# A hybrid retention and state space layer on 8 cores: the states' share of the outputs computed tokens-first and scaled on VectorE, with the forward walk inside the chunks

## The chip, the cores and the metric

The kernel runs on 8 cores of one Trainium2 chip. Each core computes one batch element; nothing is exchanged between cores. The metric is the time of the slowest core in microseconds (us). The five engines of a core are TensorE (PE in the profile; its weight loads are PEld), VectorE (DVE), ScalarE (ACT), GpSimd (POOL) and SyncE (SP, which only issues transfers here).

## What is computed

The layer projects 256 context tokens and 2048 latent tokens (1024 channels) into two branches, retention and state space, and merges them. The change is in the state space branch. It has 8 groups of 4 heads of 64 channels with a state of 128, and it runs once forward and once backward over the tokens. Per chunk of tokens (the kernel's chunks are 128 long):

```python
scores = einsum('bcign,bcjgn->bcijg', qc, kc)                  # C_i . B_j
y_intra = einsum('bcijgr,bcjgrp->bcigrp', scores * decay, vc)
y_inter = einsum('bign,bgrpn->bigrp', q_ch, s) * exp(a_ch)     # the states' share of the output
s_new = exp(a_ch[:, -1]) * s + einsum('bjgn,bjgrp->bgrpn', k_ch, to_end * v_ch)
...
ys = y_ssd + D * x_ssd;  ys = ys * silu(z);  ys = ys * rsqrt(mean(ys * ys) + EPS)   # per group
```

The channels x, B (`k`) and C (`q`) come out of a projection, a centred convolution of 5 taps and a silu.

## The kernel before

The program runs in stages: norms and modulation, retention (`stage_r`), step sizes and decays (`stage_p`), state space (`stage_s`), output projections (`stage_o`). Each engine's list is written out by hand in `on_pe`, `on_act`, `on_dve`, `on_pool`, `on_sp`; an engine works its list strictly in order, and `wait_ge(*ct.at(name, ...))` names what a step waits for.

`stage_s` loops over groups G = -1 to 7. Within a group there are 16 **slots** c, one per chunk of 128 tokens, and after them, between groups, the **walk** of the states over 17 tiles. Interleaved with the slots of group G is the preparation of group G+1: four projections k = 0 to 3 (B, x, x, C; `project`, L1073, weights `wxS` loaded by POOL's queue), copied by ScalarE into `raw` (L1225), convolved by VectorE in 5 `tap` steps (L1326 the first, L1329 the others, one f32 tile `acc`), and passed through silu into `BT`, `xsT`, `CT` by ScalarE (`conv`, L1236 and L1239). Slots 4k to 4k+3 hold the taps of projection k. The gate z (`z_unit`, L1082, silu at L1246) is projected in slots 7, 11, 15 and behind them.

A slot c of group G does the following. PE: the exponents of chunk c+1 (`exponents`, L1095 and L1097, banks 0 and 1), its scores (`scores`, L1108, bank 4 or 5), every second slot a sum of squares (`squares`, L1115), the outputs of chunk c (`outputs`, L1134 to L1139: skip, masked scores `Ms`, and the states `S_st` against the scaled `Cs`), then projections. ScalarE: the exponentials of c+1 into `Dec` (`decays`, L1212), in even slots the inverse root of the group norm (`root`, L1262 and L1264), copies, in odd slots `square` (L1254), and in slots 3, 7, 11 the silu of a convolution. Exp and silu need different tables, so ACT_TABLE_LOAD stands at each change. VectorE: `masked` (L1339: scores times `Dec` into `Ms`), a tap or two, in odd slots `gated` (L1351: outputs times z), in even slots `finish` (L1358: times the root). POOL: `scaled_c` (L1418: `CT` times exp(a), with exp(a) repeated over all partitions in `ecb`, fetched by a transfer of 512 KB per chunk from `ec_scr`). `stage_p` stores `ec_scr` with 16 transfers (L821).

The walk of group G+1 transposes x and B into tokens-first tiles `XB` (L1153, copied at L1269), weights them on POOL (`xw`, L1443), multiplies on PE (L1162 forward, L1163 backward, banks 0 and 1), and updates both directions together on VectorE (`chain`: L1370 decays the 128x512 state, L1374 adds); ScalarE stores each state in `S_st` (L1273). Five projections of the group after next stand in it. Banks 6 and 7 are used in turn by a list of `units` (projections, z, squares): a unit waits until the unit two ahead of it is read out (`freed`).

## Time and profile before

| | before |
|---|---|
| three runs, median (lowest to highest) | 2732.2 us (2647.56 to 2775.9) |
| the profiled execution | 2648.02 us |
| its span (slowest core; the others from 2633.3) | 2647.0 us |
| PE busy | 1972.5 us (75%) |
| DVE busy | 1342.3 us (51%) |
| ACT busy | 1056.9 us (40%) |
| POOL busy | 868.7 us (33%) |
| clock granted to PE, slowest core, share of full | 0.848 |

The span runs from the first to the last instruction. Busy times are sums over the whole span and its stages. A row of the trace names line, engine and operation, then what is written and read; "idle before" is how long the engine waited and for whom. `stage_s` lies between about 860 and 2180 us; from slot 0 of one group to slot 0 of the next it takes about 159 us.

### The profile page before, as it was taken

What the parts mean: (1) busy time and instruction counts of PE and PEld (TensorE: products, weight loads), DVE (VectorE), ACT (ScalarE), POOL (GpSimd) and SP (SyncE); (2) the same over time, 40 slices, a digit from 0 to 9 for tenths busy, and PEclk for the clock granted to TensorE, in tenths of its full rate; (3) what the DMA queues carried; (4) which work ended last, traced back from release to release, by engine and by line L of the source; (5) the groups of instructions that cost most, each with busy time, mean ns of one, the idle gap of its engine ahead of it and who ended that gap; (6) DMA issues with size and microseconds to landing.
All of it is one profiled execution on the core that took longest, in us unless ns stands there. A gap on an engine that the chain in (4) does not pass through costs nothing.

```text
span 2647.0 us, 36557 instructions; the slowest of 8 cores (2633.3 to 2647.0 us)
## 1 busy us (share of the span) xinstructions
PE 1972.5 (75%) x11555; PEld 1011.4 (38%) x11744; DVE 1342.3 (51%) x1499; ACT 1056.9 (40%) x1758; POOL 868.7 (33%) x744
## 2 busy tenths in 40 slices
PE   7729989989883467667586776867667564999996
PEld 7614444444432223333343333333333231444442
DVE  0263545555553457668585766757668540111125
ACT  0124445353534235545454454545445432232213
POOL 0002333333331134353543535344353540001224
PEclk9759999999997778778787787868778666999999
DMA  4371113030102404324042441414323147256233
GB/s 147 119 172 28 21 23 54 17 56 21 29 25 49 64 4 96 74 57 102 31 102 52 79 92 31 108 33 97 74 53 92 35 115 202 62 113 165 64 135 120
DMA packets 181435, 199.44 MB, mean 75 GB/s; under 512 B 42322, under 2 KB 155986, under 8 KB 180819
## 3 DMA queue, kind: packets, MB, share of 16 engines
q1 hardware_dynamic: 112610, 165.50, 20.8%
q0 software_dynamic: 68640, 31.59, 10.2%
q8 instruction: 101, 1.65, 0.3%
q14 instruction: 84, 0.69, 0.1%
HBM read 201.38 MB, written 27.27 MB: 86 GB/s over the span
## 4 chain that ended last, share of the span: by engine, by line
PE 50%; issue 13%; DVE 13%; ACT 9%; DMA 6%; POOL 6%; SPq 1%; DVEq 1%; POOLq 0%; ACTq 0%
PE ps_all L1073 7%; PE ps_all L1554 7%; PE ps_all L380 5%; PE ps_all L369 4%; DVE s_acc L1329 4%; PE ps_all L1546 3%; POOL s_xw L1443 3%; PE ps_all L1082 3%; PE ps_all L196 2%; PE ps_all L1097 2%; DMA s_wst<-w_ret_o 2%; PE ps_all L1095 2%; DVE s_T L1370 1%; ACT s_XB L1269 1%; PE ps_all L402 1%
## 5 line engine op out<-in xcount | busy, mean ns | idle before, releaser
L1418 POOL TENSOR_TENSOR s_Cs<-s_CT,s_ecb 128x1024 bf16<-128x1024 bf16 x128 | 316.1, 2477 | 477.0 <-DMA s_ecb<-ec_scr 277.2
L1073 PE MATMUL ps_all<-s_hT,s_wxS 128*128 128x512 bf16 (+1 forms) x1177 | 308.2, 416 | 88.4 <-DMA s_wxS<-w_in 41.1
L1329 DVE SCALAR_TENSOR_TENSOR s_acc<-s_raw,s_vecs,s_acc 128x2308 f32<-128x2308 f32 (+1 forms) x128 | 368.6, 2880 | 2.4
L380 PE MATMUL ps_all<-s_wR,s_hT 128*128 128x512 bf16 x1066 | 251.0, 384 | 13.4 <-ACT s_Gs L544 11.9
L1554 PE MATMUL ps_all<-s_yB,s_wo 128*128 128x512 bf16 x1005 | 232.9, 382 | 25.8 <-ACT s_wo L1579 24.8
L1443 POOL TENSOR_TENSOR s_xw<-s_XB,s_wall 128x256 bf16<-128x256 bf16 x272 | 191.1, 736 | 176.4 <-ACT s_XB L1269 176.4
L1073 PEld LDWEIGHTS ps_all<-s_hT,s_wxS 128*128 128x128 bf16 x1216 | 126.9, 111 | 224.5 <-issue 136.5
L1339 DVE TENSOR_TENSOR s_Ms<-ps_all,s_Dec 128x1024 bf16<-128x1024 f32 x128 | 155.7, 1217 | 87.3 <-ACT s_Dec L1212 87.2
L1225 ACT ACTIVATE s_raw<-ps_all 128x512 f32<-128x512 f32 (+1 forms) x152 | 85.1, 561 | 271.7 <-PE ps_all L1073 271.7
L1162 PE MATMUL ps_all<-s_xw,s_XB 128*128 128x256 bf16 x136 | 45.4, 335 | 155.1 <-POOL s_xw L1443 137.0
L1212 ACT ACTIVATE s_Dec<-ps_all 128x512 f32<-128x512 f32 x256 | 146.5, 594 | 36.0 <-PE ps_all L1097 33.7
L1554 PEld LDWEIGHTS ps_all<-s_yB,s_wo 128*128 128x128 bf16 x1024 | 100.9, 99 | 148.8 <-issue 30.1
L380 PEld LDWEIGHTS ps_all<-s_wR,s_hT 128*128 128x128 bf16 x1088 | 105.0, 99 | 134.8 <-issue 25.1
L1546 PE MATMUL ps_all<-s_hT,s_wg 128*128 128x512 bf16 x500 | 122.9, 386 | 26.8 <-DVE s_mT L1616 12.7
L1082 PE MATMUL ps_all<-s_hT,s_wzS 128*128 128x512 bf16 x490 | 121.7, 399 | 25.7 <-ACT s_szT L1246 22.4
L1374 DVE TENSOR_TENSOR s_S<-s_T,ps_all 128x512 f32<-128x512 f32 x128 | 88.1, 689 | 79.1 <-PE ps_all L1163 66.0
L1097 PE MATMUL ps_all<-s_ER,s_EL 15*128 15x512 bf16 x256 | 115.7, 452 | 16.0 <-issue 11.7
L1095 PE MATMUL ps_all<-s_negm,s_identb 128*128 128x512 bf16 x220 | 98.6, 448 | 35.7 <-DVE s_S L1374 29.2
L1370 DVE TENSOR_TENSOR s_T<-s_S,s_ET 128x512 f32<-128x512 f32 x128 | 106.1, 829 | 36.5 <-ACT s_S_st L1273 25.0
L1326 DVE TENSOR_SCALAR s_acc<-s_raw,s_vecs 128x2308 f32<-128x2308 f32 (+1 forms) x32 | 51.6, 1612 | 143.1 <-ACT s_xsT L1239 66.6
L590 ACT ACTIVATE s_yn<-ps_all,s_nmr,s_rstd 128x512 f32<-128x512 f32 x64 | 46.3, 774 | 194.9 <-DVE s_nmr L712 194.9
L369 PE MATMUL ps_all<-s_hT,s_wR 128*128 128x512 bf16 x494 | 119.6, 388 | 5.5 <-ACT s_KT L535 4.5
(199 smaller groups left out, 4064.8 us busy)
## 6 DMA issues: line engine op xcount, KB each, us to landing
s_ecb<-ec_scr SPq DMA_DIRECT2D x128, 512.0 KB, 4.7
s_wst<-w_mod SPq DMA_DIRECT2D x12, 1024.0 KB, 5.4
s_xt<-x SPq DMA_DIRECT2D x16, 512.0 KB, 4.6
s_wR<-w_in POOLq DMA_DIRECT2D x8, 1024.0 KB, 12.5
yrT_scr<-s_yT SPq DMA_DIRECT2D x32, 256.0 KB, 2.3
s_wxS<-w_in POOLq DMA_DIRECT2D x32, 256.0 KB, 5.2
ysT_scr<-s_ysT SPq DMA_DIRECT2D x64, 128.0 KB, 2.2
s_yB<-yrT_scr SPq DMA_DIRECT2D x4, 2048.0 KB, 17.1
```

The lines of the kernel that those rows point to most:

```text
L369: ins = pe.matmul(ps, lhsT=wR["kq".index(kind)][:, kc, t * 128:(t + 1) * 128], rhs=hT[:, kc, 256 + b * 512:768 + b * 512], start=(kc == 0) ...
L380: ins = pe.matmul(ps, lhsT=hT[:, kc, tt * 128:(tt + 1) * 128], rhs=wR[2 if kind == "v" else 3][:, kc, :], start=(kc == 0), stop=(kc == 7))
L1073: ins = pe.matmul(ps[:, 0:w], lhsT=wx[k][:, kc, :], rhs=hT[:, kc, t0:t0 + w], start=(kc == 0), stop=(kc == 7))
L1082: ins = pe.matmul(ps, lhsT=wz[:, kc, fc * 128:(fc + 1) * 128], rhs=hT[:, kc, 256 + blk * 512:768 + blk * 512], start=(kc == 0), stop=(kc = ...
L1095: pe.matmul(bank(d), lhsT=identb[:], rhs=negm[:, d, :], start=True, stop=False)
L1097: pe.matmul(bank(d).rearrange("p (r i) -> p r i", r=4), lhsT=EL[32 * d:32 * d + 15, m % 2, o:o + 128], rhs=ER[32 * d:32 * d + 15, m % 2, : ...
L1329: dve.scalar_tensor_tensor(out=acc[:, u:2308], in0=raw[k % 2][:, u + kk:2308 + kk], scalar=wk, in1=acc[:, u:2308], op0=ALU.mult, op1=ALU.a ...
L1339: dve.tensor_tensor(out=Ms[c % 2][:].rearrange("p d r i -> p (d r) i"), in0=bank(4 + c % 2)[:, 0:128].unsqueeze(1).broadcast_to([128, 8, 1 ...
L1418: pool.tensor_tensor(out=Cs[c % 2][:].rearrange("p d r i -> p (d r) i"), in0=CT[:, u0:u0 + 128].unsqueeze(1).broadcast_to([128, 8, 128]), ...
L1443: ins = pool.tensor_tensor(out=xw[s % 4][:, d, :].rearrange("p (r q) -> p r q", q=64), in0=XB[:, t, 0:256].rearrange("p (r q) -> p r q", q ...
L1546: ins = pe.matmul(bank(2 + u % 2), lhsT=wg[n % 2][:, kc, f * 128:(f + 1) * 128], rhs=hT[:, kc, 256 + tb * 512:256 + (tb + 1) * 512], start ...
L1554: ins = pe.matmul(bank(u % 2), lhsT=wo[n % 2][:, kc, f * 128:(f + 1) * 128], rhs=yB[:, tb, kc, :], start=(kc == 0), stop=(kc == 15))
```

## The change

The states' share of the outputs is now computed with tokens as the output's rows: `inter` multiplies `CT` of a chunk (as weights) with both states (128x512 in bank 5), VectorE scales the result by exp(a) per token and head out of a resident table `ecs` into `gi` (`scaled_inter`), and `outputs` adds it with four 128x128 matmuls against the identity. `scaled_c`, `ecb`, the transfers from `ec_scr` and the 16 stores that fill it are gone. Only the backward direction is walked between groups, 256 wide; the forward direction (`fwd_x` on POOL, `fwd_state` on PE, `fwd_update` on VectorE, `fwd_copy` on ScalarE) goes three steps into the walk and 14 into slots 0 to 13. Exponents and scores run two chunks ahead instead of one; scores has one bank. `XB` is double and its transposes and copies sit in slots 4 to 14. The taps stand behind a slot's other VectorE work, save the last tap of each projection. Only two `wxS` tiles are left of four, and three instead of five weight loads open the stage. The diff, cut to its core (renames, buffers, POOL's and ScalarE's back-walk twins left out):

```diff
-                    act.activation(out=EC[:, q * 512:(q + 1) * 512], in_=bank(lbank[q])[0:64, :], func=AF.Exp).then_inc(*ct.step("ecx", q))
...
+                for q in range(4):
+                    act.wait_ge(*ct.at("cmm", q))
+                    act.activation(out=ecs[:, q % 2 * 8:q % 2 * 8 + 8, q // 2, :], in_=bank(lbank[q])[:, 0:256].rearrange("p (a b) -> p a b", b=32), func=AF.Exp)
...
-                return ({"p": "raw", "z": "sz", "ssq": "rbl"}[u[0]],) + u[1:]
+                return ({"p": "raw", "z": "sz", "ssq": "rbl", "t": "xbev", "fs": "fadd"}[u[0]],) + u[1:]
...
+                    if c >= 1:
+                        pe.wait_ge(*ct.at("Ms", g, c - 1))
...
+                def inter(g, c):
+
+                    if c >= 1:
+                        pe.wait_ge(*ct.at("gi", g, c - 1))
...
+                    pe.wait_ge(*ct.at("Sfc", g, c))
+                    u0 = ytok(2 + c)
+                    pe.matmul(bank(5)[:, 0:256], lhsT=CT[:, u0:u0 + 128], rhs=Sf_st[c % 2][:], start=True, stop=True)
+                    pe.matmul(bank(5)[:, 256:512], lhsT=CT[:, u0:u0 + 128], rhs=Sb_st[:, c, :], start=True, stop=True).then_inc(*ct.step("inter", g, c))
...
-                    pe.wait_ge(*ct.at("Cs", g, c))
                     pe.wait_ge(*ct.at("Ms", g, c))
+                    pe.wait_ge(*ct.at("gi", g, c))
+                    for q in range(2):
+                        for d in range(2):
+                            pe.matmul(yb[:, q, :], lhsT=gi[c % 2][:, d, q * 128:(q + 1) * 128], rhs=identb[:], start=(q == 0 and d == 0), stop=False, skip_group_check=True)
...
+                            if c < 14:
+                                exponents(G, c + 2)
                             if c < 15:
-                                exponents(G, c + 1)
-                                scores(G, c + 1)
+                                inter(G, c + 1)
+                            if c < 14:
+                                fwd_state(G, c + 3)
                             if c >= 2 and c % 2 == 0:
                                 squares(G, c // 2 - 1)
                             outputs(G, c)
...
+                        if G >= 0 and c < 14:
+                            scores(G, c + 2)
...
                     for s in range(17):
-                        state(g, s)
-                        if s % 2 == 1 and s < 9:
-                            transposes(g, s + 1)
-                            if s + 2 < 9:
-                                transposes(g, s + 2)
+                        back_state(g, s)
+                        if s in (2, 4, 6):
+                            fwd_state(g, s // 2 - 1)
                         if s in (6, 8, 10, 12, 14) and g < 7:
                             project(("p", g + 1, 0, (s - 6) // 2))
...
-                            if c < 15:
-                                decays(G, c + 1)
+                            if c < 14:
+                                decays(G, c + 2)
                             if c >= 2 and c % 2 == 0:
                                 root(G, c // 2 - 1)
                         new = slot_units(G + 1, c)
                         for u in new:
                             if u[0] == "p":
                                 raw_copy(u)
+                            elif u[0] == "t":
+                                xb_copy(u)
+                        if G >= 0 and c < 14:
+                            fwd_copy(G, c + 2)
...
+                    dve.tensor_tensor(out=gi[c % 2][:].rearrange("p d (r q) -> p d r q", q=64), in0=bank(5).rearrange("p (d r q) -> p d r q", d=2, r=4),
+                                      in1=ecs[:, c, :, g * 4:(g + 1) * 4].unsqueeze(3).broadcast_to([128, 2, 4, 64]), op=ALU.mult).then_inc(*ct.step("gi", g, c))
...
+                    dve.wait_ge(*ct.at("fmm", g, t))
+                    dve.tensor_tensor(out=Sf32[t % 2][:], in0=Tf32[:], in1=ps, op=ALU.add).then_inc(*ct.step("fadd", g, t))
...
                 for G in range(-1, 8):
                     for c in range(16):
                         k, j = c // 4, c % 4
-                        if G < 7:
-                            tap(G + 1, k, j + 1 if j > 0 else 0)
-                        if G >= 0 and c < 15:
-                            masked(G, c + 1)
-                        if G < 7 and j == 0:
-                            tap(G + 1, k, 1)
+                        if G < 7 and j == 3:
+                            tap(G + 1, k, 4)
                         if G >= 0:
+                            if c < 15:
+                                masked(G, c + 1)
+                                scaled_inter(G, c + 1)
+                            if c < 14:
+                                fwd_update(G, c + 3)
                             if c >= 2 and c % 2 == 0:
                                 finish(G, c // 2 - 1)
                             if c % 2 == 1:
                                 gated(G, c // 2)
+                        if G < 7 and j < 3:
+                            if j == 0:
+                                tap(G + 1, k, 0)
+                            tap(G + 1, k, j + 1)
                     if G >= 0:
                         finish(G, 7)
                     if G == 7:
                         break
                     for s in range(17):
-                        chain(G + 1, s)
+                        back_update(G + 1, s)
+                        if s in (2, 4, 6):
+                            fwd_update(G + 1, s // 2 - 1)
                     masked(G + 1, 0)
+                    scaled_inter(G + 1, 0)
...
+                def fwd_x(g, t):
+                    if t >= 2:
+                        pool.wait_ge(*ct.at("fmm", g, t - 2))
+                    weighted(g, xwf[t % 2], t, 0).then_inc(*ct.step("xwf", g, t))
...
                 for G in range(-1, 8):
                     for c in range(16):
-                        if G >= 0 and c < 15:
-                            scaled_c(G, c + 1)
-                        if c % 4 == 1:
-                            weights(G + 2, c // 4)
+                        if G >= 0 and c < 14:
+                            fwd_x(G, c + 3)
+                        if c in (0, 4) and G < 7:
+                            weights(G + 1, 2 + c // 4)
+                        if c in (8, 12):
+                            weights(G + 2, c // 4 - 2)
                         if c == 2 and G >= 0:
                             weights(G + 1, 4)
                     if G == 7:
                         break
-                    skip_weights(G + 1)
                     for s in range(17):
-                        weighted_x(G + 1, s)
-                    scaled_c(G + 1, 0)
+                        back_x(G + 1, s)
+                        if s in (2, 4, 6):
+                            fwd_x(G + 1, s // 2 - 1)
+                        if s == 3:
+                            skip_weights(G + 1)
```

VectorE, slots 3 to 5 of a group (`s_Ms` masked, `s_e` gated, `s_ysT` finish, `s_acc` tap). Before:

```order
L1329 SCALAR_TENSOR_TENSOR s_acc<-s_raw,s_vecs,s_acc 128x2308
L1339 TENSOR_TENSOR s_Ms<-ps_all,s_Dec 128x1024
L1351 TENSOR_TENSOR s_e_1<-ps_all,s_szT 128x512
L1326 TENSOR_SCALAR s_acc<-s_raw,s_vecs 128x2308
L1339 TENSOR_TENSOR s_Ms<-ps_all,s_Dec 128x1024
L1329 SCALAR_TENSOR_TENSOR s_acc<-s_raw,s_vecs,s_acc 128x2308
L1358 TENSOR_TENSOR s_ysT<-s_e_1,s_rb 128x512
L1329 SCALAR_TENSOR_TENSOR s_acc<-s_raw,s_vecs,s_acc 128x2308
```

After, from slot 3's masked step to slot 5's first tap row (`s_gi` scaled_inter, `s_Tf`/`s_Sf` the forward update):

```order
L1373 TENSOR_TENSOR s_Ms<-ps_all,s_Dec 128x1024
L1382 TENSOR_TENSOR s_gi<-ps_all,s_ecs 128x512
L1433 TENSOR_TENSOR s_Tf<-s_Sf_1,s_ET 128x256
L1438 TENSOR_TENSOR s_Sf_0<-s_Tf,ps_all 128x256
L1394 TENSOR_TENSOR s_e_1<-ps_all,s_szT 128x512
L1373 TENSOR_TENSOR s_Ms<-ps_all,s_Dec 128x1024
L1382 TENSOR_TENSOR s_gi<-ps_all,s_ecs 128x512
L1433 TENSOR_TENSOR s_Tf<-s_Sf_0,s_ET 128x256
L1438 TENSOR_TENSOR s_Sf_1<-s_Tf,ps_all 128x256
L1401 TENSOR_TENSOR s_ysT<-s_e_1,s_rb 128x512
L1360 TENSOR_SCALAR s_acc<-s_raw,s_vecs 128x2308
L1363 SCALAR_TENSOR_TENSOR s_acc<-s_raw,s_vecs,s_acc 128x2308
```

The finish step of slot 4 (`s_ysT`, with `s_rb` of ScalarE) stood behind the two taps; now it stands ahead of them, and three more operations stand behind each masked one.

VectorE, the end of the walk and the first slot. Before (`s_T`/`s_S`, both directions):

```order
L1374 TENSOR_TENSOR s_S_1<-s_T,ps_all 128x512
L1370 TENSOR_TENSOR s_T<-s_S_1,s_ET 128x512
L1374 TENSOR_TENSOR s_S_0<-s_T,ps_all 128x512
L1339 TENSOR_TENSOR s_Ms<-ps_all,s_Dec 128x1024
L1326 TENSOR_SCALAR s_acc<-s_raw,s_vecs 128x2308
L1339 TENSOR_TENSOR s_Ms<-ps_all,s_Dec 128x1024
L1329 SCALAR_TENSOR_TENSOR s_acc<-s_raw,s_vecs,s_acc 128x2308 x2
```

After (`s_Tb`/`s_Sb`, backward alone):

```order
L1417 TENSOR_TENSOR s_Tb<-s_Sb_1,s_ET 128x256
L1422 TENSOR_TENSOR s_Sb_0<-s_Tb,ps_all 128x256
L1417 TENSOR_TENSOR s_Tb<-s_Sb_0,s_ET 128x256
L1422 TENSOR_TENSOR s_Sb_1<-s_Tb,ps_all 128x256
L1417 TENSOR_TENSOR s_Tb<-s_Sb_1,s_ET 128x256
L1422 TENSOR_TENSOR s_Sb_0<-s_Tb,ps_all 128x256
L1373 TENSOR_TENSOR s_Ms<-ps_all,s_Dec 128x1024
L1382 TENSOR_TENSOR s_gi<-ps_all,s_ecs 128x512
L1373 TENSOR_TENSOR s_Ms<-ps_all,s_Dec 128x1024
L1382 TENSOR_TENSOR s_gi<-ps_all,s_ecs 128x512
L1433 TENSOR_TENSOR s_Tf<-s_Sf_0,s_ET 128x256
L1438 TENSOR_TENSOR s_Sf_1<-s_Tf,ps_all 128x256
L1360 TENSOR_SCALAR s_acc<-s_raw,s_vecs 128x2308
```

Each step of the walk is half as wide, and two masked steps stand ahead of the first tap.

PE, from a projection of slot 1 into slot 2. Before:

```order
L1073 MATMUL ps_all<-s_hT,s_wxS 128x512 x8
L1095 MATMUL ps_all<-s_negm,s_identb 128x512
L1097 MATMUL ps_all<-s_ER,s_EL 128x512
L1095 MATMUL ps_all<-s_negm,s_identb 128x512
L1097 MATMUL ps_all<-s_ER,s_EL 128x512
L1108 MATMUL ps_all<-s_CT,s_BT 128x128
L1115 MATMUL ps_all<-s_sqb,s_onesb 128x256 x2
L1134 MATMUL ps_all<-s_dD,s_XB 64x128
```

After, the same place of slots 3 and 4 (`s_Sf_st`, `s_Sb_st` in `inter`; `s_xwf` in `fwd_state`; `s_gi` in `outputs`):

```order
L1073 MATMUL ps_all<-s_hT,s_wxS 128x512 x8
L1108 MATMUL ps_all<-s_CT,s_BT 128x128
L1095 MATMUL ps_all<-s_negm,s_identb 128x512
L1097 MATMUL ps_all<-s_ER,s_EL 128x512
L1095 MATMUL ps_all<-s_negm,s_identb 128x512
L1097 MATMUL ps_all<-s_ER,s_EL 128x512
L1121 MATMUL ps_all<-s_Sf_st,s_CT 128x256
L1122 MATMUL ps_all<-s_Sb_st,s_CT 128x256
L1180 MATMUL ps_all<-s_xwf,s_XB 128x256
L1129 MATMUL ps_all<-s_sqb,s_onesb 128x256 x2
L1146 MATMUL ps_all<-s_identb,s_gi 128x128 x4
```

The scores moved from behind the exponents to ahead of them, right behind the projection, and `inter` and `fwd_state` stand between exponents and squares.

## Rows read from the trace of the kernel before

**Rows 1.** the page's first line: span of the slowest core
```profile
span 2647.0 us, 36557 instructions; the slowest of 8 cores (2633.3 to 2647.0 us)
```

**Rows 2.** stretches: columns are us, busy (x count) per engine, PE clock, DMA share, GB/s
```profile
1479.49:1580.45 100.96, 78.12 (x610) 39.10 (x620) 83.44 (x51) 50.25 (x78) 38.64 (x20) 0.85 0.46 95
1580.45:1638.50 58.05, 32.33 (x164) 16.57 (x164) 26.76 (x34) 27.82 (x42) 30.64 (x39) 0.74 0.11 31
2109.82:2177.30 67.48, 53.60 (x467) 28.59 (x473) 31.40 (x32) 28.74 (x54) 30.58 (x14) 0.63 0.37 113
```

**Rows 3.** DVE groups of one period, 1479.49 to 1638.5: count | busy, mean ns | idle before
```profile
L1329 DVE SCALAR_TENSOR_TENSOR s_acc<-s_raw,s_vecs,s_acc 128x2308 f32<-128x2308 f32 x12 | 37.1, 3090 | 0.1
L1339 DVE TENSOR_TENSOR s_Ms<-ps_all,s_Dec 128x1024 bf16<-128x1024 f32 x16 | 19.4, 1214 | 7.5 <-ACT s_Dec L1212 7.5
...
L1358 DVE TENSOR_TENSOR s_ysT<-s_e,s_rb 128x512 bf16<-128x512 f32 x8 | 8.8, 1096 | 11.5 <-ACT s_rb L1264 11.5
L1326 DVE TENSOR_SCALAR s_acc<-s_raw,s_vecs 128x2308 f32<-128x2308 f32 x3 | 5.8, 1929 | 8.8 <-ACT s_BT L1239 4.4 <-ACT s_xsT L1239 4.4
...
L1326 DVE TENSOR_SCALAR s_acc<-s_raw,s_vecs 128x2048 f32<-128x2048 f32 x1 | 1.3, 1285 | 4.4 <-ACT s_xsT L1239 4.4
```

**Rows 4.** POOL groups of the same period
```profile
L1418 POOL TENSOR_TENSOR s_Cs<-s_CT,s_ecb 128x1024 bf16<-128x1024 bf16 x16 | 36.9, 2313 | 66.6 <-DMA s_ecb<-ec_scr 41.2 <-PE ps_all L1139 25.4
L1443 POOL TENSOR_TENSOR s_xw<-s_XB,s_wall 128x256 bf16<-128x256 bf16 x34 | 23.9, 736 | 20.8 <-ACT s_XB L1269 20.8
```

**Rows 5.** DVE in time: start us, us, operation [idle before <-releaser]
```profile
1533.02 1.42 DVE L1326 TENSOR_SCALAR s_acc<-s_raw,s_vecs 128x2308 f32<-128x2308 f32 x1 [4.41 <-ACT s_xsT L1239]
1536.46 1.22 DVE L1339 TENSOR_TENSOR s_Ms<-ps_all,s_Dec 128x1024 bf16<-128x1024 f32 x1 [2.01 <-ACT s_Dec L1212]
1537.60 2.61 DVE L1329 SCALAR_TENSOR_TENSOR s_acc<-s_raw,s_vecs,s_acc 128x2308 f32<-128x2308 f32 x1
...
1570.95 1.21 DVE L1339 TENSOR_TENSOR s_Ms<-ps_all,s_Dec 128x1024 bf16<-128x1024 f32 x1
1572.08 0.68 DVE L1351 TENSOR_TENSOR s_e<-ps_all,s_szT 128x512 f32<-128x512 f32 x1
1572.68 2.34 DVE L1329 SCALAR_TENSOR_TENSOR s_acc<-s_raw,s_vecs,s_acc 128x2048 f32<-128x2048 f32 x1
```

**Rows 6.** ScalarE in time, from the square of slot 7 to the root of slot 8
```profile
1528.76 0.63 ACT L1254 ACTIVATE s_sqb<-s_e 128x512 bf16<-128x512 f32 x1 [2.41 <-DVE s_e L1351]
...
1530.70 2.22 ACT L1239 ACTIVATE s_xsT<-s_acc,s_vecs 128x2308 bf16<-128x2308 f32 x1
1532.83 1.06 ACT L1246 ACTIVATE s_szT<-ps_all 128x512 bf16<-128x512 f32 x2
1533.91 1.28 ACT L1212 ACT_TABLE_LOAD   x1
...
1536.74 0.42 ACT L1264 ACTIVATE s_rb<-s_rb 128x256 f32<-128x256 f32 x1
```

**Rows 7.** DVE in time, between the slots of two groups
```profile
1591.99 0.69 DVE L1358 TENSOR_TENSOR s_ysT<-s_e,s_rb 128x512 bf16<-128x512 f32 x1 [11.55 <-ACT s_rb L1264]
...
1632.84 0.69 DVE L1374 TENSOR_TENSOR s_S<-s_T,ps_all 128x512 f32<-128x512 f32 x1 [0.17 <-DVE s_T L1370]
...
1634.50 0.69 DVE L1374 TENSOR_TENSOR s_S<-s_T,ps_all 128x512 f32<-128x512 f32 x1 [0.17 <-DVE s_T L1370]
1638.50 1.22 DVE L1339 TENSOR_TENSOR s_Ms<-ps_all,s_Dec 128x1024 bf16<-128x1024 f32 x1 [3.31 <-ACT s_Dec L1212]
```

**Rows 8.** PE in time, two projections of the walk
```profile
1616.60 3.19 PE L1073 MATMUL ps_all<-s_hT,s_wxS 128*128 128x512 bf16 x7 [0.21 <-issue]
...
1620.08 1.89 PE L1073 MATMUL ps_all<-s_hT,s_wxS 128*128 128x512 bf16 x8
```

**Rows 9.** the queue of SP ahead of the stage
```profile
838.95 11.05 SPq L821 DMA_DIRECT2D ec_scr<-s_EC  x16
...
855.09 1.18 SPq L826 DMA_DIRECT2D ya_scr<-s_spY  x1
```

262 lines of the change are left out of this document (143 added, 119 removed).

## Prediction

> **What bounds the kernel now.** The page's span is 2647.0 us [rows 1]; the profiled execution took 2648.02, so 1.0 lies around it. The median of the three runs shown, 2732.2, is 3.2% above that, while the lowest of them is 2647.56. I make the sum against the profiled execution and forecast a run of its kind; a run like the median would stand about 3% higher.
>
> The table of stretches comes first [rows 2]. A period of a group is 159.0 us: 100.96 for the 16 slots, 58.05 from the last gated step to the first masked step of the next group. In the slots VectorE is busy for 83.4 of 100.96, PE for 78.1 and POOL for 38.6. In the walk nobody is busy for more than 32.3 of 58.05, so there it is a chain of waits. The last group, which prepares nothing, takes 67.5 with VectorE busy for 31.4 and PE at a clock of 0.63.
>
> The groups of VectorE over one period come next [rows 3], since the slots follow it. It waits three times 4.4 us for a silu (8.8 + 4.4 = 13.2) and 7.5 for `Dec`. Of these 7.5, 3.3 belong to the end of the walk [rows 7], so 4.2 lie in the slots. Idle time to win back in the slots is thus 13.2 + 4.2 = 17.4. The rest of the idle time is small: VectorE all but bounds the slots. A tap of 2308 takes 3.09 on average there and 2.61 where nothing disturbs it [rows 3, 5], a finish step 1.10 against about 0.68 for the gated step of equal width [rows 3, 5]. Masked steps, which read PSUM and one tile, stay at 1.21 everywhere. I read that as VectorE held up by POOL, which spends 36.9 on `Cs` [rows 4].
>
> **The walk.** VectorE first waits 11.55 for the root of the last norm and finishes it (0.69) [rows 7]. That chain (square, silu of C, four silu of z, root) is untouched. Then come 17 steps. An undisturbed one is now 1634.50 - 1632.84 = 1.66 [rows 7]: 0.69 + 0.17 + 0.69 + 0.11. No row has a 256 wide VectorE operation here. By the row a masked step of 1024 takes 1.21 and a gated one of 512 takes 0.68 [rows 5], 1.04 ns per column, so 256 wide is 0.41; the bounds are 0.34 (half of 0.69) and 0.69. I take 0.41: a step is 0.41 + 0.17 + 0.41 + 0.11 = 1.10. The walk becomes 11.55 + 0.79 + 0.5 (first copy) + 16 x 1.10 + 2.15 (forward steps 0 to 2: one copy of 0.33, two updates of 0.91) + 3.31 to the first masked step [rows 7] = 35.9. PE runs five projections inside. One took 3.19 for seven matmuls, soon after it 1.89 for eight [rows 8]; two steps last 2.2 now, so a slow one holds the walk up. I add 1.5: **37.4, or 20.6 less than 58.05**. POOL is no cover any more: its 34 operations of 0.74 [rows 4] become 17 backward ones, and the first four can be ready early, since `XB` is double and the transposes are done in slots 4 to 14. If ScalarE or PE can't follow 1.10, the ceiling is the old 1.66: 16 x 0.55 = 8.8 of the gain are lost.
>
> **The slots.** VectorE gets new work. An independent operation starts about 0.08 before the one ahead ends (gated 0.68, the next 0.60 later [rows 5]). 16 `gi` of 512 at 0.60 are 9.6. 14 forward updates at 0.41 + 0.17 + 0.33 = 0.91 are 12.7. Eight taps now stand right behind the tap that they need, 0.25 each: 2.0. Together +24.3.
>
> The waits: the silu waits of 4.4 vanish, because each projection's last tap is followed by two slots' heads. But the order of VectorE puts the finish step of slots 4, 8 and 12 ahead of the taps, and its root comes late. ScalarE does the square (1528.76), loads a table, does the silu, two z silu, loads the table back, does `Dec`, and has the root at 1536.74 + 0.42 = 1537.16 [rows 6]. That is 8.4 behind the square's start, 8.55 behind the end of the gated step; without z (1.06) it is 7.5. VectorE reaches its finish after only 1.13 + 0.60 + 0.91 = 2.64. **The new stall is 5.0 + 6.0 + 6.0 = 17.0**, in place of 17.4. Before, two taps covered this root; now nothing does, and both taps queue behind it. I add 0.6 for the second masked step right behind the first, and 1.0 for `inter` behind slow exponents. Waits: 18.6 - 17.4 = +1.2.
>
> The hold-up by POOL shrinks. Before it is 12 x 0.48 + 8 x 0.42 + 3 x 0.5 = 10.6 [rows 3, 5] for 36.9 of `Cs` (the 0.5 compares 1.93 with 1.42). Fourteen `xwf` of 0.74 replace it [rows 4]; in proportion 10.4 of POOL cost 3.0. That is -7.6. Bounds: 0 saved, 10.6 saved.
>
> Slots: 24.3 + 1.2 - 7.6 = **+17.9**. The change there costs nearly what the walk gives back. The transfers of `ecb`, 41.2 of POOL's waiting [rows 4], were almost all hidden behind VectorE.
>
> The Trainium skill, ScalarE: Activation LUTs, section "What ACT_TABLE_LOAD costs", puts a switch of tables at 1.283 plus a drain of 1.380 us. The row shows the load at 1533.91 for 1.28 and the `Dec` behind it done before the root at 1536.74 [rows 6], which leaves no room for such a drain. By the page three stalls with two switches each would be 8.3 longer per group and the forecast 58 higher, near 2656.
>
> **PE in the slots.** Its exponents are a chunk further ahead, but its scores stand behind the projection, and in even slots the projection waits for this slot's forward update (units two apart). After `fadd` PE needs 1.9 for a projection [rows 8] plus scores; VectorE has a finish and a tap, 0.60 + 2.53, so at full clock PE is hidden.
>
> **The rest.** The first walk has no norm ahead of it but the same 17 steps: -20.6. The last group: VectorE would need 16 x (1.13 + 0.60 + 0.60) + 12.7 = 50, PE at a low clock the old 53.6 and somewhat more [rows 2]; between 50 and 67.5 I take 59.5: -8. Ahead of the stage the 16 stores hold SP for 11.05, and the last store that the stage needs is issued at 855.09 [rows 9]; the copies feeding it are on ScalarE, so I take -2 (bounds 0 and -11). Three weight loads instead of five I take at nothing.
>
> **Sum.** Seven periods at 17.9 - 20.6 = -2.7 are -18.9; with -20.6, -8 and -2 that is -49.5: 2647.0 - 49.5 + 1.0 = **2598**.
>
> **Rivals.**
> A. The walk gains, and the stall in slots 4, 8, 12 is half of what I count and POOL costs VectorE nothing: 8.5 + 3.0 less per group, 7 x 11.5 = 80: 2518; with only the stall, 2539. For it: squares may come earlier relative to VectorE. Against it: the list puts decays and both table loads ahead of the root in any case.
> B. POOL's `xwf` holds VectorE for its full length: 10.4 instead of 3.0, 7.4 x 7 = +52: 2650. Against it: the 36.9 of `Cs` cost only 10.6 [rows 3, 4]. The Trainium skill, GPSIMD Engine Reference, "Key points", says that VectorE instructions with two SBUF inputs contend with GpSimd; the taps and the forward decay are such, the masked and `gi` steps aren't.
> C. The walk keeps 1.66 a step, held by ScalarE's copies or PE: 8 x 8.8 = +70: 2668. For it: before, a projection of 3.19 stopped the chain once; against it, ScalarE's share is halved too.
> D. Slower. In slots PE runs at its lower level (1.2 of 2.4 GHz, as in the 3.19 for seven matmuls [rows 8]). Then projection, scores, exponents and `inter` follow VectorE's `fadd` in one line: 0.15 + 3.65 + 0.3 = 4.1 against 3.1 that VectorE fills, and `inter` another 1.8 + 0.4 against 1.13: 2.1 a slot. In 11 slots that is 23 a group, 162 in all: 2760. It decides from 8 of 11 slots (16.8 a group, 2716). Against it: the clock in the slots is 0.85 [rows 2].
>
> **Chances.** Forecast 0.45 (its own range 2578 to 2618), A 0.18, B 0.12, C 0.16, D 0.09. About what a measurement of this kernel tells from no change is 2%, so faster is below 2595: A and not quite half of the forecast, 0.38. Slower (over 2701): D and a little of C, 0.10. Within 2%: 0.52. The range leaves out D and the low half of A: 2530 to 2670.
>
> **What would show it.** Right: per period the walk is 36 to 39 us and the slots 116 to 120; the 256 wide VectorE operations are near 0.41; VectorE waits three times 5 to 6 us for the root ahead of slots 4, 8 and 12's finish and no longer for the silu; taps are near 2.7; the last group near 60. Wrong: slots near 108 (A), taps still over 3.0 (B), walk steps near 1.6 that end on ScalarE or PE (C), masked or `gi` waiting for PE in most slots at a clock below 0.7 (D).

## The result, and the profile after

| | before | after |
|---|---|---|
| median (lowest to highest) | 2695.1 (2647.56 to 2775.9), 4 runs | **2610.6** (2608.83 to 2614.35), 4 runs |
| the profiled execution | 2648.02 | 2614.35 |
| span by core | 2633.3 to 2647.0 | 2584.7 to 2613.3 |

Executions of either kernel are now and then disturbed and some per cent longer; without those the ratio of after to before is **0.984, interval 0.982 to 0.986**, and below a run is told by its profiled execution, which is undisturbed (where no ratio stands, too few undisturbed executions were there for one). The forecast was 2598, its range 2530 to 2670. So the change gains 1.6%, clear of noise and inside the 2% to which the prediction gave 0.52.

The slowest core is 4 before and 7 after. I cut each core's trace at the same events of VectorE: the first tap of the stage, the first masked step of each group, its last gated step, the last finish step. Means over the eight cores, in us:

| stretch | before | after | moved | forecast |
|---|---|---|---|---|
| start of the span to the first tap | 893.2 | 894.3 | +1.1 | -2 |
| first tap to first masked step (first walk in it) | 113.9 | 93.2 | -20.7 | -20.6 |
| slots, per group of seven | 100.79 | 116.58 | +15.8 | +17.9 |
| walk, per group of seven | 56.98 | 39.07 | -17.9 | -20.6 |
| last group | 66.80 | 63.22 | -3.6 | -8 |
| behind the stage | 461.7 | 460.8 | -0.9 | 0 |
| span | 2640.0 | 2601.1 | -38.9 | -49.5 |

The 10.6 that are missing are, but for 0.2 of rounding, 7 x 2.7 = 18.9 in the walks, 4.4 in the last group and 3.1 ahead of the stage, less 7 x 2.1 = 14.7 in the slots and 0.9 behind the stage. The slowest core moved by 5 less than the mean (2647.0 to 2613.3), as core 7 has a late start (first tap at 901.1) and a last group of 65.1.

Stretches of core 7 after (columns as in [rows 2]): slots, walk, last group.

```profile
1464.30:1580.80 116.50, 93.64 (x667) 44.75 (x666) 94.15 (x95) 61.04 (x101) 18.75 (x19) 0.87 0.15 22
1580.80:1621.41 40.61, 24.62 (x86) 9.35 (x86) 17.74 (x40) 19.06 (x35) 15.46 (x24) 0.71 0.09 10
2084.57:2149.66 65.09, 55.77 (x455) 27.29 (x454) 49.97 (x76) 33.88 (x68) 7.35 (x12) 0.74 0.06 17
```

VectorE still paces the slots, but PE is now as busy (93.6 against 94.2). The groups of VectorE over that period, against [rows 3]:

```profile
L1363 DVE SCALAR_TENSOR_TENSOR s_acc<-s_raw,s_vecs,s_acc 128x2308 f32<-128x2308 f32 (+1 forms) x16 | 41.0, 2561 | 0.8
L1373 DVE TENSOR_TENSOR s_Ms<-ps_all,s_Dec 128x1024 bf16<-128x1024 f32 x17 | 20.7, 1220 | 14.9 <-ACT s_Dec L1235 7.5 <-PE ps_all L1108 7.4
L1382 DVE TENSOR_TENSOR s_gi<-ps_all,s_ecs 128x512 bf16<-128x512 f32 x16 | 10.9, 683 | 1.4 <-PE ps_all L1122 1.4
L1417 DVE TENSOR_TENSOR s_Tb<-s_Sb,s_ET 128x256 f32<-128x256 f32 x16 | 8.2, 510 | 1.4
L1433 DVE TENSOR_TENSOR s_Tf<-s_Sf,s_ET 128x256 f32<-128x256 f32 x16 | 7.3, 458 | 0.0
...
L1401 DVE TENSOR_TENSOR s_ysT<-s_e,s_rb 128x512 bf16<-128x512 f32 x8 | 5.5, 688 | 23.6 <-ACT s_rb L1285 23.6
```

The wait for the silu is gone, the one for the root went from 11.5 to 23.6, and one for the scores (L1108) is new. Taps fell from 3.09 to 2.61 (2.56 with the narrower ones among them) and finish steps from 1.10 to 0.69. The new waits in time, between two groups and then in slots 4 and 8:

```profile
1437.99 0.69 DVE L1401 TENSOR_TENSOR s_ysT<-s_e,s_rb 128x512 bf16<-128x512 f32 x1 [14.20 <-ACT s_rb L1285]
...
1439.12 0.42 DVE L1417 TENSOR_TENSOR s_Tb<-s_Sb,s_ET 128x256 f32<-128x256 f32 x1
1439.72 0.42 DVE L1422 TENSOR_TENSOR s_Sb<-s_Tb,ps_all 128x256 f32<-128x256 f32 x1 [0.17 <-PE ps_all L1174]
...
1500.20 0.69 DVE L1401 TENSOR_TENSOR s_ysT<-s_e,s_rb 128x512 bf16<-128x512 f32 x1 [5.10 <-ACT s_rb L1285]
...
1526.81 1.23 DVE L1373 TENSOR_TENSOR s_Ms<-ps_all,s_Dec 128x1024 bf16<-128x1024 f32 x1 [3.57 <-PE ps_all L1108]
...
1531.97 0.69 DVE L1401 TENSOR_TENSOR s_ysT<-s_e,s_rb 128x512 bf16<-128x512 f32 x1 [1.77 <-ACT s_rb L1285]
```

A state step of 256 is 0.42 + 0.17 + 0.42 + 0.11, and the wait of 14.20 was 11.55 before [rows 7]. PE says why, between groups and in slot 7:

```profile
1428.52 6.26 PE L1082 MATMUL ps_all<-s_hT,s_wzS 128*128 128x512 bf16 x16 [5.09 <-ACT s_szT L1267]
...
1522.90 3.61 PE L1082 MATMUL ps_all<-s_hT,s_wzS 128*128 128x512 bf16 x16 [1.62 <-DVE s_Sf L1438]
1526.35 0.22 PE L1108 MATMUL ps_all<-s_CT,s_BT 128*128 128x128 bf16 x1
```

In slot 7 the z units wait for the forward update and hold the scores. Between groups 16 z matmuls behind a gap of 5.09 take 6.26 instead of 3.61. The granted clock is 0.57 over these 6.26 and 1.00 over the 3.61, so they ran mostly at the lower level, 1.2 GHz.

### The profile page after: what moved, and what is told of

It reads as the page before. It is cut to its first block, busy times and chain, and to the rows that moved or that the text cites. A ratio compares the mean times of both kernels' runs of the same rounds, so it can differ in the third digit from the quotient of the medians.

```text
span 2613.3 us, 37545 instructions; the slowest of 8 cores (2584.7 to 2613.3 us)
## 1 busy us (share of the span) xinstructions
PE 2048.6 (78%) x11496; PEld 1005.0 (38%) x11496; DVE 1374.8 (53%) x1891; ACT 1072.6 (41%) x1886; POOL 575.7 (22%) x616
## 4 chain that ended last, share of the span: by engine, by line
PE 53%; DVE 17%; issue 13%; ACT 8%; DMA 4%; POOL 2%; POOLq 2%; DVEq 1%; SPq 1%; ACTq 0%
PE ps_all L1628 7%; PE ps_all L1073 7%; PE ps_all L379 6%; PE ps_all L368 4%; PE ps_all L1620 4%; PE ps_all L1082 4%; PE ps_all L195 3%; DVE s_acc L1363 3%; PE ps_all L1097 3%; PE ps_all L1095 2%; DVE s_Ms L1373 2%; POOLq L129 2%; DVE s_gi L1382 2%; PE ps_all L401 1%; DMA s_wst<-w_ret_o 1%
## 5 line engine op out<-in xcount | busy, mean ns | idle before, releaser
L1073 PE MATMUL ps_all<-s_hT,s_wxS 128*128 128x512 bf16 (+1 forms) x1216 | 320.9, 419 | 109.0 <-DVE s_Sf L1438 47.3
L1363 DVE SCALAR_TENSOR_TENSOR s_acc<-s_raw,s_vecs,s_acc 128x2308 f32<-128x2308 f32 (+1 forms) x128 | 328.0, 2563 | 7.5
L379 PE MATMUL ps_all<-s_wR,s_hT 128*128 128x512 bf16 x1088 | 258.7, 390 | 12.1 <-ACT s_Gs L543 11.8
L1502 POOL TENSOR_TENSOR s_xwf<-s_XB,s_wall 128x256 bf16<-128x256 bf16 x136 | 103.8, 764 | 410.5 <-PE ps_all L1180 409.9
L1502 POOL TENSOR_TENSOR s_xwb<-s_XB,s_wall 128x256 bf16<-128x256 bf16 x136 | 118.7, 883 | 281.2 <-ACT s_XB L1290 149.6
L1082 PE MATMUL ps_all<-s_hT,s_wzS 128*128 128x512 bf16 x512 | 137.2, 429 | 49.4 <-ACT s_szT L1267 41.6
L1401 DVE TENSOR_TENSOR s_ysT<-s_e,s_rb 128x512 bf16<-128x512 f32 x64 | 44.1, 689 | 165.3 <-ACT s_rb L1285 164.6
L1095 PE MATMUL ps_all<-s_negm,s_identb 128*128 128x512 bf16 x256 | 115.0, 449 | 17.8 <-DVE s_Sb L1422 16.7
L1690 DVE TENSOR_TENSOR s_mT<-ps_all,s_sg 128x512 bf16<-128x512 f32 x32 | 22.0, 691 | 192.1 <-PE ps_all L1628 153.3
L1666 ACT ACTIVATE s_sg<-ps_all 128x512 f32<-128x512 f32 x64 | 37.6, 592 | 191.2 <-PE ps_all L1620 191.1
L1482 POOL DMA_DIRECT2D s_wxS<-w_in x32 | 29.7, 928 | 342.1 <-PE ps_all L1073 287.6
## 6 DMA issues: line engine op xcount, KB each, us to landing
s_wR<-w_in POOLq DMA_DIRECT2D x8, 1024.0 KB, 13.1
```

Of the source, the lines that this page charges most:

```text
L379: ins = pe.matmul(ps, lhsT=hT[:, kc, tt * 128:(tt + 1) * 128], rhs=wR[2 if kind == "v" else 3][:, kc, :], start=(kc == 0), stop=(kc == 7))
L1073: ins = pe.matmul(ps[:, 0:w], lhsT=wx[k % 2][:, kc, :], rhs=hT[:, kc, t0:t0 + w], start=(kc == 0), stop=(kc == 7))
L1082: ins = pe.matmul(ps, lhsT=wz[:, kc, fc * 128:(fc + 1) * 128], rhs=hT[:, kc, 256 + blk * 512:768 + blk * 512], start=(kc == 0), stop=(kc = ...
L1095: pe.matmul(bank(d), lhsT=identb[:], rhs=negm[:, d, :], start=True, stop=False)
L1363: dve.scalar_tensor_tensor(out=acc[:, u:2308], in0=raw[k % 2][:, u + kk:2308 + kk], scalar=wk, in1=acc[:, u:2308], op0=ALU.mult, op1=ALU.a ...
L1502: return pool.tensor_tensor(out=out[:].rearrange("p (r q) -> p r q", q=64), in0=XB[g % 2][:, t, 0:256].rearrange("p (r q) -> p r q", q=64) ...
```

## The experiments

All are edits of the changed kernel. Ratios are to the kernel before, as the 0.984 above is. The table has the time of the profiled execution and, for the three stretches, means over its eight cores:

| kernel | execution | slots | walk | last group |
|---|---|---|---|---|
| after | 2614.4 | 116.6 | 39.1 | 63.2 |
| finish late | 2570.4 | 111.7 | 38.9 | 59.4 |
| scores early | 2612.0 | 116.5 | 39.0 | 61.7 |
| both | 2563.8 | 111.6 | 38.9 | 59.4 |
| z behind inter | 2566.6 | 110.2 | 39.5 | 64.3 |
| z behind forward state | 2553.8 | 108.9 | 39.4 | 62.0 |
| one deep | 2731.8 | 131.2 | 39.3 | 81.7 |
| POOL load | 2705.6 | 124.8 | 42.7 | 76.5 |
| POOL load, cut | 2671.8 | 122.3 | 41.4 | 63.2 |
| warm z | 2601.1 | 116.7 | 37.7 | 61.1 |
| walk first | 2603.4 | 116.8 | 37.8 | 64.2 |
| ends | 2617.6 | 116.6 | 39.1 | 68.9 |
| two extra in the last group | 2613.4 | 116.8 | 39.3 | 60.9 |
| all | 2549.3 | 108.9 | 38.1 | 68.4 |
| all, walk first | 2544.8 | 108.9 | 37.1 | 69.9 |
| what pays | 2542.9 | 109.1 | 37.2 | 62.0 |

### The stall in slots 4, 8 and 12

**Finish late.** VectorE:

```diff
-                            if c >= 2 and c % 2 == 0:
+                            if c >= 2 and c % 2 == 0 and (j or G == 7):
                                 finish(G, c // 2 - 1)
...
                             tap(G + 1, k, j + 1)
+                            if G >= 0 and c >= 4 and j == 0:
+                                finish(G, c // 2 - 1)
```

> The changed kernel (2610.6 us, its slots 116.6 a group) with the finish step of slots 4, 8 and 12 put behind the two taps of the slot. Its output is the reference's. Theory S (the order on VectorE makes the stall: both taps queue behind a root that comes late): the waits for the root, 5.1 in slot 4 and 1.8 to 2.7 in slots 8 and 12, vanish behind 4 us of taps: 8.7 to 10 less a group, slots near 107, 2545 to 2550 us. Rival T (PE's and ScalarE's chain sets the slot, and VectorE only meets it there): the wait turns up again at the next masked step, slots stay within 2 of 116.6, 2600 to 2611.

Slots fell by 4.9: between the two. From masked step to masked step, slots 4 and 5 together are only 0.2 shorter, slot 8 is 1.9 and slot 12 2.6 shorter. In slots 8 and 12 the wait for the scores stayed (3.6 each on the mean), and the root's wait behind it (1.9 and 2.5) vanished behind the taps, as in S. In slot 4 the root's 5.05 came back as 1.74 for the silu, 2.34 for the scores of the next step and 0.74 for `inter`: theory T. VectorE and PE there (core 2):

```profile
1472.96 1.42 DVE L1360 TENSOR_SCALAR s_acc<-s_raw,s_vecs 128x2308 f32<-128x2308 f32 x1 [1.76 <-ACT s_BT L1260]
...
1479.63 1.23 DVE L1373 TENSOR_TENSOR s_Ms<-ps_all,s_Dec 128x1024 bf16<-128x1024 f32 x1 [1.92 <-PE ps_all L1108]
```

```profile
1475.76 2.88 PE L1073 MATMUL ps_all<-s_hT,s_wxS 128*128 128x512 bf16 x8 [3.27 <-ACT s_rb L1283]
```

PE's projection waits for a bank that ScalarE reads out with the first step of the root, and the scores stand behind the projection. So in slot 4 the late root holds PE too, wherever VectorE's finish step stands.

**Scores early.** PE, in slots 7 and 11: `scores(G, c + 2)` ahead of the two `z_unit`.

> The changed kernel with scores of slots 7 and 11 put ahead of the two z units on PE. Theory S (the 3.6 to 4.1 us that the masked step of slots 8 and 12 waits for its scores and the 1.8 to 2.7 for the root behind it are one stall, since the root is due at the same time either way): the wait for the scores vanishes and the wait for the root grows by as much; slots within 1.5 of 116.6, 2600 to 2612. Rival U (they are two stalls in a row): 7.4 less a group, slots near 109, 2559.

116.52, no change: S in size and not in its mechanism. The wait for the scores went, but a wait for `inter` took its place (3.8 in slot 8, 3.7 in slot 12), and the wait for the root stayed at 2.0 and 2.5 instead of growing. The edit moved the stall to PE's next result.

**Both.**

> Both edits: the finish step of slots 4, 8, 12 behind the taps, and the scores of slots 7 and 11 ahead of z. Theory S: together they remove the whole stall that I had put at 17.0, as it is now: 5.1 + 2 x (3.6 + 1.8 to 2.7) = 15.9 to 17.7 a group; slots near 100, 2490 to 2505. If PE (93.6 busy in 116.5) becomes the bound, slots of 103 to 106, 2515 to 2540. Rival T: slots over 112, 2580 to 2611.

Ratio 0.969 (0.966 to 0.971), but slots of 111.64, the same as with finish late alone, and T's bound of 112 is nearer than S's 100. With scores and root out of the way VectorE waits at the next thing that PE does behind z (core 2):

```profile
1483.54 1.21 DVE L1377 TENSOR_TENSOR s_Ms<-ps_all,s_Dec 128x1024 bf16<-128x1024 f32 x1
1488.57 0.69 DVE L1386 TENSOR_TENSOR s_gi<-ps_all,s_ecs 128x512 bf16<-128x512 f32 x1 [3.82 <-PE ps_all L1122]
```

So the root was not the only thing due there: PE's z units held the slot as well.

**z behind inter.** Finish late, and PE issues the z units of slots 7 and 11 behind the next slot's `inter`:

```diff
                                 inter(G, c + 1)
+                            if c in (8, 12) and G < 7:
+                                z_unit(("z", G + 1, c // 4 - 2, 0))
+                                z_unit(("z", G + 1, c // 4 - 2, 1))
...
-                            else:
+                            elif c == 15 or G < 0:
                                 z_unit(u)
```

> The changed kernel with the finish step of slots 4, 8, 12 behind the taps, and on PE the z units of slots 7 and 11 moved behind the exponents and inter of the next slot. Its output is the reference's. The two edits before this one (finish late alone, and with scores early) both gave slots of 111.65, where VectorE waits for inter 3.8 and 3.6 us in slots 8 and 12. Theory V (PE's order holds those slots: the z units wait for the forward update and hold scores, exponents and inter of the next chunk): VectorE runs on to the taps and waits there only for the silu, 2.5 us earlier each: slots 106 to 107.5, 2525 to 2540. Rival Y (ScalarE's list with two table loads sets them anyway): slots 110.5 to 112, 2558 to 2570.

Slots 110.2 against 111.6: far from V and at the edge of Y's range, and the time, 2566.6, is inside Y's. Ratio 0.969 (0.967 to 0.972), no better than both, as the walks are 0.6 longer each and the last group, which the edit doesn't touch, took 64.3 instead of 59.4. The wait moved once more, to the forward state's matmul, whose bank a z unit keeps until its silu:

```profile
1495.41 0.42 DVE L1441 TENSOR_TENSOR s_Sf<-s_Tf,ps_all 128x256 f32<-128x256 f32 x1 [3.36 <-PE ps_all L1180]
```

**z behind the forward state.** The same, with z also behind `fwd_state` and its place in `units` moved.

> The changed kernel with finish late in slots 4, 8, 12, and the z units of slots 7 and 11 behind exponents, inter and now also the forward state matmul of the next slot. Its output is the reference's. In the run before this one (z ahead of the forward state) slots were 110.2 and VectorE waited 3.36 us in slots 8 and 12 for that state's matmul, whose PSUM bank was held by a z unit until its silu. Theory V2 (each stall sits on the next thing behind z): this wait goes, the tap then waits about 1.7 for the silu, so 1.3 to 1.7 earlier twice a group: slots 106.8 to 107.6, 2545 to 2552 us. Rival Y2 (z is now so late that its silu holds the decays on ScalarE): slots 109.5 to 112, 2565 to 2580.

Slots 108.85 and a ratio of 0.962 (0.959 to 0.965), between V2 and Y2: 1.35 less in all, where I expected 1.3 to 1.7 twice. The wait for L1180 is gone, 3.4 in each of the two slots. VectorE now waits 1.7 for the silu in each, as expected, and 0.4 and 0.7 more for the root.

### What the deeper chunks are worth

**One deep.** PE and ScalarE do chunk c+1 in slot c, as before:

```diff
-                                exponents(G, c + 2)
+                                exponents(G, c + 1)
...
-                                decays(G, c + 2)
+                                decays(G, c + 1)
```

> The changed kernel with exponents and decays one chunk ahead again, as in the kernel before, all else as changed: what the deeper chunks are worth by themselves. Its output is the reference's. Theory D1 (from the forward update PE needs a projection of 1.9, scores and four exponent matmuls of 1.3, and ScalarE 1.1 for Dec: 4.4 against 3.1 that VectorE fills with a finish or gated step and a tap): 1.2 to 1.5 us in most slots, 10 to 16 a group, slots 127 to 132, 2680 to 2720. Rival D2 (VectorE's list hides it, depth is worth nothing): slots 116 to 119, 2608 to 2630.

131.2: D1's slots, +14.6 a group and +18.5 in the last; the time, 2731.8, is above its range. But its place was wrong: of some 35 that VectorE waits for `Dec` in a period, three waits in slots 4, 8 and 12 (6.88, 7.85 and 8.22 on core 2) are 23. ScalarE there loads a table, does the silu, loads again, and only then `Dec`:

```profile
1526.38 1.28 ACT L1258 ACT_TABLE_LOAD   x1
1527.68 2.22 ACT L1258 ACTIVATE s_BT<-s_acc,s_vecs 128x2308 bf16<-128x2308 f32 x1
1529.91 1.28 ACT L1233 ACT_TABLE_LOAD   x1
1531.21 1.08 ACT L1233 ACTIVATE s_Dec<-ps_all 128x512 f32<-128x512 f32 x2
```

and VectorE behind it:

```profile
1532.46 1.22 DVE L1370 TENSOR_TENSOR s_Ms<-ps_all,s_Dec 128x1024 bf16<-128x1024 f32 x1 [6.88 <-ACT s_Dec L1233]
```

The second chunk of depth lets the masked step go on while ScalarE does this. Without it the change would have lost to the kernel before (2731.8 against 2648.0). That it is the new order of taps which needs the depth is likely and not shown: no run has the old order with the rest of the change.

### How POOL holds VectorE up

**POOL load.** In each slot POOL also does

```diff
+                        if G >= 0:
+                            if G * 16 + c > 0:
+                                pool.wait_ge(*ct.at("jk", *divmod(G * 16 + c - 1, 16)))
+                            pool.tensor_tensor(out=junk[:].rearrange("p d (r i) -> p (d r) i", i=128), in0=negm[:].rearrange("p d (r i) -> p (d r) i", i=128),
+                                               in1=identf[:].unsqueeze(1).broadcast_to([128, 8, 128]), op=ALU.mult).then_inc(*ct.step("jk", G, c))
```

> The changed kernel, and in each of the 128 slots POOL also multiplies 128 x 1024 constants into a scratch tile, as long as the Cs of before (about 2.3 us each, 36.9 a group); the output stays the reference's. Theory P (POOL holds VectorE's two-input SBUF operations up, in the proportion that I read from the kernel before, 10.6 per 36.9): taps go from 2.56 back to about 2.9, finish steps from 0.69 towards 1.1, slots 123 to 128, 2655 to 2690. Rival Q (the longer taps before had another cause, such as the transfers of ecb): taps stay at 2.6, slots 116 to 118, 2606 to 2620.

Slots +8.2, inside P's range, walk +3.6, and 2705.6, above it; ratio 1.022 (1.020 to 1.025). But the taps behind the first of a projection and the finish steps stayed at 2.56 and 0.69. What grew most are the forward decays, from 0.46 to 0.99 on the mean of the eight cores, which now meet the POOL work, and one first tap in three, from 1.4 or 1.6 to 2.7. A forward decay (core 4), POOL and then VectorE:

```profile
1539.03 2.13 POOL L1534 TENSOR_TENSOR s_junk<-s_negm,s_identf 128x1024 bf16<-128x1024 bf16 x1
```

```profile
1540.24 1.20 DVE L1434 TENSOR_TENSOR s_Tf<-s_Sf,s_ET 128x256 f32<-128x256 f32 x1
```

POOL ends at 1541.16, VectorE at 1541.44. Undisturbed, 0.42 would have ended at 1540.66. It waits until POOL is through: all 448 forward decays of the seven groups on eight cores that began while this POOL operation ran ended 0.28 behind it. The Trainium skill, SBUF — State Buffer, section "Terms", says that the two share a port pair that is locked for a full instruction and that the other then blocks fully; the row agrees. Masked steps, which read PSUM and one tile, stay at 1.22. The traces of the two kernels agree. Before, 293 of 672 taps of 2308 began while POOL was at work, and those took 3.76 on the mean against 2.61 alone; after the change none did.

**POOL load, cut** into four instructions of 128x256.

> The changed kernel with the same scratch multiply on POOL as in the run that took 2709 us (34.7 us of POOL a group), but cut into four instructions of 128 x 256 per slot. The output stays the reference's. Theory F (a VectorE instruction with two SBUF inputs waits until the POOL instruction that is running ends, and not longer): what a forward decay loses falls from 0.53 on the mean to at most 0.3, slots 124.8 go to 117 to 120, 2620 to 2655 us. Rival G (VectorE loses a share of POOL's busy time, however it is cut): POOL's work is a little longer, slots stay at 123 to 127, 2700 to 2725.

Slots 122.3, 2671.8, ratio 1.006 (1.004 to 1.009): neither. F's range of slots is missed by 2.3, G's by 0.7, and G's time by 28. F's mechanism is there for the most part. A forward decay now takes 0.76 on the mean of the eight cores, where it took 0.99 with POOL's work in one piece. Mostly VectorE gets in between the pieces (core 2):

```profile
1495.75 2.79 POOL L1535 TENSOR_TENSOR s_junk<-s_negm,s_identf 128x256 bf16<-128x256 bf16 x4
```

```profile
1496.97 0.41 DVE L1434 TENSOR_TENSOR s_Tf<-s_Sf,s_ET 128x256 f32<-128x256 f32 x1
```

The decay, 1496.97 to 1497.38, lies inside the four pieces, which end at 1498.54, and isn't held. In slot 4 it is held:

```profile
1508.80 2.56 POOL L1535 TENSOR_TENSOR s_junk<-s_negm,s_identf 128x256 bf16<-128x256 bf16 x4
```

```profile
1509.26 2.38 DVE L1434 TENSOR_TENSOR s_Tf<-s_Sf,s_ET 128x256 f32<-128x256 f32 x1
```

POOL is done with the four at 1511.36, VectorE's 0.42 step at 1511.64. Of the 385 forward decays of the seven groups on eight cores that began while the four ran, 246 weren't held, 76 were held to the end of one piece (0.66 on the mean) and 8 began in the fourth; 55, all in slot 4, were held over several pieces to the end of the fourth (2.2). Why slot 4 is different isn't settled. The gain per group is small because the pieces reach other work: forward decays take 3.7 less and first taps 0.6 less, but finish steps take 1.6 and the other taps 0.6 more, and waits 0.4 less. Together that is the 2.5 by which the slots fell. Why the last group lost its 13 us here (76.5 to 63.2), I did not settle.

### Between the groups

**Warm z.** PE, ahead of the last two z units:

```diff
+                    if 0 <= G < 7:
+                        for _ in range(20):
+                            pe.matmul(bank(4)[:, 128:512], lhsT=identb[:], rhs=negm[:, 0, 0:384], start=True, stop=True, skip_group_check=True)
```

> The changed kernel (fast runs near 2611, wait for the root between groups 14.2 us where the kernel before had 11.55) with 20 matmuls of 384 columns on constants, into a part of a PSUM bank that nobody reads, ahead of the last two z units of a group, where PE otherwise idles about 5 us; the output stays the reference's. Theory W (those 16 z matmuls run at 1.2 GHz after that gap, 6.26 us for what took 3.61, and the silus and the root follow them): the 16 take 3.6 again, the wait for the root falls to 11.6, the walk to 36.3 a group, 18 us in all: 2592. Rival X (ScalarE's own list, not PE, sets the root): the z matmuls get faster, the wait stays within 0.7 of 14, 2606 to 2612.

Ratio 0.981 (0.979 to 0.983), walk 37.7. In the seven walks of cores 0, 2, 5 and 7 the wait for the root is 11.55 in every one of the kernel before, 13.33 on the mean after (11.55 to 14.70) and 11.94 here, with 23 of the 28 within 0.4 of 11.55. Core 2:

```profile
1568.92 3.41 PE L1207 MATMUL ps_all<-s_negm,s_identb 128*128 128x384 bf16 x20
1574.11 3.61 PE L1082 MATMUL ps_all<-s_hT,s_wzS 128*128 128x512 bf16 x15 [1.78 <-ACT s_szT L1270]
...
1581.22 0.69 DVE L1404 TENSOR_TENSOR s_ysT<-s_e,s_rb 128x512 bf16<-128x512 f32 x1 [11.83 <-ACT s_rb L1288]
```

W in its mechanism. The gain is 1.3 a group instead of 2.8, mostly since I took the 14.2 of one row for the mean. On every core the walk is shorter than the shortest of the changed kernel (37.4 to 38.1 against 38.3 to 39.9), though the whole times are only 13 apart and the intervals of the two ratios touch. On all eight cores the 16 z matmuls ahead of the root took 3.61 in all 56 walks before. After, they took 5.2 to 6.5 in 39 of the 56, with waits of 13.1 to 14.7, and 3.61 in the other 17, with waits of 11.6 to 11.8; here 42 of 56 took 3.61.

**Walk first.** `back_update` 0 to 2 ahead of the last `finish`, and their `back_state` ahead of `squares(G, 7)`.

> The changed kernel with the first three backward steps ahead of the last finish step of the group on VectorE, and their state matmuls ahead of the last squares on PE. Its output is the reference's. Theory R (VectorE stands idle 14 us for the root and the walk's chain starts only behind it, so the steps that fit into the wait are free): 0.5 + 2 x 1.1 = 2.7 a group off the walk, 39.1 to 36.4, 19 us in all: 2590. Rival Z (the copies of the states on ScalarE, which stand behind the root, hold step 3 so that nothing is won): walk within 0.7 of 39.1, 2606 to 2612.

Walk 37.75, 1.3 less, between R and Z: half of R's gain. The root is still 1.0 late at the finish step, so VectorE is not free of it; the first state's matmul comes late too, since it stands behind z on PE (core 2):

```profile
1583.68 0.42 DVE L1418 COPY s_Sb<-ps_all 128x256 f32<-128x256 f32 x1 [11.19 <-PE ps_all L1174]
...
1587.55 1.14 DVE L1405 TENSOR_TENSOR s_ysT<-s_e,s_rb 128x512 bf16<-128x512 f32 x1 [1.00 <-ACT s_rb L1289]
```

### The two ends

**Ends.** The four exponentials into `ecs` behind the splits on ScalarE, and 8 extra matmuls a slot in the last group, from its slot 2 on.

> Two edits in places that do not touch: ahead of the stage the four exponentials into ecs stand behind the six splits on ScalarE; in the last group PE does 8 extra matmuls of 384 columns on constants per slot into the y bank that is free (their result is overwritten). The output stays the reference's. Theory H (the exponentials, which wait behind 4-byte matmuls on PE, delay the splits by 6 us and so the stores and the stage): the last ya_scr store is issued near 851 instead of 857.7, and the first tap starts at 888 on the mean of the cores instead of 894. Rival K (a weight load or the loads of the stage set the start): first tap 893 to 895. Theory L (the last group takes 62 to 65 us on some cores and 59.5 on others because PE drops to 1.2 GHz there): 59.4 on all cores. Rival M (the extra matmuls, 1.4 us a slot, cost more than they give): 63 to 68. With H and L 2600 us.

Ahead of the stage: from the first copy into `AT` (the start of what the edit touches) to the first tap it is 58.5 before, 56.9 after and 53.3 here; to the last store 20.2, 21.9 and 17.9. H in sign, 3.7 instead of 6. After, ScalarE (core 4) has four exponentials waiting for PE ahead of the first split:

```profile
843.15 1.68 ACT L874 ACTIVATE s_ecs<-ps_all 128x256 f32<-128x256 f32 x4 [3.67 <-PE ps_all L853]
844.73 1.90 ACT L876 ACTIVATE s_spA<-s_AT 64x2048 bf16<-64x2048 f32 x1
```

In the last group M, just above its range: 68.9. The 8 matmuls more a slot make PE the bound, busy for 63.3 of 66.9 on core 1, where the granted clock is 0.95. So this run does not tell what the clock alone is worth.

**Two extra** a slot instead of eight, and no other edit.

> The changed kernel with two extra matmuls of 384 columns on constants in each slot of the last group. The output stays the reference's. In the changed kernel's trace that group takes 59.5 us at a granted clock of 0.90, 62.7 at 0.83 and 65.1 at 0.74. Theory L (the clock makes the difference): with a little more work PE keeps 2.4 GHz, all cores take 59.5 to 61 at a clock of 0.9, 2606 us. Rival M2 (the extra work does not keep the clock up, or is itself on the path): cores stay spread from 60 to 67, 2610 to 2615.

60.9 on the mean, but spread from 58.9 to 63.6, and 0.984 as a ratio (0.980 to 0.989): inconclusive as a cure. The clock and the length go together in both kernels, the last group of cores 2, 0 and 5 of after and of 1 and 0 here:

```profile
2065.42:2124.96 59.54, 47.08 (x449) 24.09 (x454) 49.17 (x76) 33.20 (x68) 7.37 (x12) 0.90 0.07 19
2072.59:2135.31 62.72, 52.45 (x455) 25.42 (x454) 49.54 (x76) 33.50 (x68) 7.37 (x12) 0.83 0.07 18
2076.55:2141.69 65.14, 55.81 (x455) 27.23 (x454) 49.96 (x76) 33.88 (x68) 7.35 (x12) 0.74 0.06 17
```

```profile
2078.33:2137.25 58.92, 51.43 (x483) 25.67 (x482) 49.21 (x76) 33.93 (x68) 7.35 (x12) 0.93 0.07 19
2081.37:2145.01 63.64, 57.09 (x483) 28.18 (x482) 49.92 (x76) 34.25 (x68) 7.35 (x12) 0.82 0.06 17
```

In the changed kernel VectorE waits 1.3 for `inter` in the last group on core 2 and 5.4 on core 5. And in finish late and in both, which leave the last group's instructions as they are, it takes 59.4 at a granted clock of 0.90 on all eight cores. So the clock there does not follow from the group's own instructions. That it makes the group longer is argued from PE's longer matmuls and these waits, and not shown by an edit of its own.

### Together

**All** joins z behind the forward state, the ends and warm z; a second kernel adds walk first.

> The edits of the two kernels above together, and the 20 extra matmuls ahead of the last two z units of a group (alone they took the walk from 39.1 to 37.7). The output stays the reference's. If the effects add: slots 107.2, walk 37.7, 6 us at the start and 4 in the last group, 7 x 10.8 + 10 = 86 less than 2611: 2520 to 2530. Rival (ScalarE or PE, now without slack, takes part of it back): 2540 to 2560.

> The kernel above with also the first three backward steps ahead of the last finish step (alone they took the walk from 39.1 to 37.75, since their state matmuls stand behind the z units and come only 3 us ahead of the root). The output stays the reference's. If it adds to the warm z units: walk 36.2 to 36.7, 8 to 10 us less than the kernel above. Rival (both edits win the same wait): within 3 us of it.

2549.3 (ratio 0.961, 0.957 to 0.965), in the rival's range, with slots of 108.9, the walk at 38.1 and 68.4 in the last group, which the eight matmuls cost. Walk first adds 1.0 a group, 5 in all: half of it. So the last kernel leaves out the extra matmuls of the last group.

> The edits that each showed a gain: finish late and z units last in slots 8 and 12 (slots 108.85), exponentials behind the splits (first tap 3.7 us earlier from the first copy of the stage), 20 extra matmuls ahead of the last z units, the first three backward steps ahead of the last finish step. The output stays the reference's. If they add: slots 108.9, walk 37.1, last group 60 to 65: 2535 to 2545, ratio to the kernel before 0.955 to 0.960. Rival (the last group at the low clock and PE's longer list take it back): 2548 to 2556.

**2542.9, ratio 0.957 (0.954 to 0.961)**: the edits add, as expected. It beats both kernels.

## Why the prediction was right or wrong

**The walk.** The step of 1.10 was right: 0.42 + 0.17 + 0.42 + 0.11, and the first walk came to the forecast within 0.1 of 20.6. What failed is the term "VectorE first waits 11.55 for the root": I called that chain untouched. It is 13.3 on the mean, because PE's last z units now run mostly at 1.2 GHz (granted 0.55 to 0.70) behind a gap in 39 of 56 walks: the gap ahead of them is 4.7 on the mean where it was 1.5, and they take 5.2 to 6.5 where they took 3.61; warm z takes 1.4 of the 1.8 back. The walk then is 37.7, against 37.4 forecast. So 1.7 of the 2.7 that are missing a group are the root's; the other 1.0 is that the walk before was 57.0 on the mean, where I took the 58.05 of one row [rows 2]. Rival C fell.

**The slots.** The stall "5.0 + 6.0 + 6.0 = 17.0" is there in sum: 5.1, and on core 7 the waits for scores of 7.4 and the rest of the root's, 23.6 - 14.2 - 5.1 = 4.3, together 16.8. But in slots 8 and 12 two thirds of it are a wait for PE's scores. The step "at full clock PE is hidden" failed there: it counted a projection behind `fadd` and left out the two z units, 3.61 and a wait of 1.62 ahead of them. It cost nothing in the sum, since the root is due still later, as forecast. ScalarE works through from the square to the root without waiting for PE (core 7, slots 7 and 8):

```profile
1523.39 0.63 ACT L1275 ACTIVATE s_sqb<-s_e 128x512 bf16<-128x512 f32 x1 [0.18 <-DVE s_e L1394]
...
1531.38 0.42 ACT L1285 ACTIVATE s_rb<-s_rb 128x256 f32<-128x256 f32 x1
```

That is 8.41 from the start of the square to the end of the root; the prediction had 8.4. But the step decided what a cure is worth: putting the finish step behind the taps gave 4.9 and not 17. The drain of 1.380 that the Trainium skill, ScalarE: Activation LUTs, section "What ACT_TABLE_LOAD costs", adds to a load did not come; after, too, the silu starts 0.01 behind the end of the load (ScalarE, the same stretch):

```profile
1524.04 1.28 ACT L1260 ACT_TABLE_LOAD   x1
1525.33 2.22 ACT L1260 ACTIVATE s_xsT<-s_acc,s_vecs 128x2308 bf16<-128x2308 f32 x1
```

**POOL.** "In proportion 10.4 of POOL cost 3.0" failed. The cost is a hold to the end of POOL's work, so it hangs on what VectorE has in hand at that moment. Here `xwf` meets masked steps, or taps that are already running; taps stay at 2.56, and the forward decays lose 0.04 each, 0.6 a group. That is 10.6 - 0.6 = 10.0 saved instead of 7.6, and it accounts for the 2.1 by which the slots came out shorter than forecast, with 0.3 left over. Rival B fell, though a hold for as long as POOL works is what the runs show where the two meet, and so did A, whose stall was to be half; D's place, masked steps waiting for PE, appeared in two slots of 16.

**The last group** was forecast at 59.5 and takes 59.5 where PE is granted 0.90 of the clock, but 62.7 to 65.1 on seven of eight cores. The term was taken as a value between VectorE's 50 and the old 67.5, with PE's lower level priced only as "somewhat more"; PE is busy for 55.8 of 65.1 on core 7.

**Ahead of the stage** the stretch that the change touches went from 58.5 to 56.9, the 2 that I took. The start of that stretch itself lies 2.7 later after than before (834.7 and 837.4). It lies between 831.9 and 838.4 in the fifteen edited kernels, none of which touches what runs ahead of it: scatter.

**Depth** was a step without a price of its own, though the sum counts the 4.2 of waits for `Dec` in the slots as won. Taking it out costs 117 us (2731.8 - 2614.4).

## What to carry to other kernels

When one late result stalls a strictly ordered engine, list everything that is due at the same time on the other engines: removing the latest one gains only the distance to the next (4.9 of 17 here, then nothing, 1.4 and 1.4). An edit that opens a gap on TensorE changes the price of the matmuls behind it, so an "untouched" chain that holds matmuls is not untouched. Price GpSimd's work by which VectorE instructions it meets and which of the two starts first, not by its length alone.

## What was not expected of the hardware

Four short GpSimd instructions in a row mostly let a VectorE instruction with two SBUF inputs in between them, but in one slot of each group they held it to 0.28 behind the end of the fourth (2.38 for a step of 0.42). The hold goes both ways: an `xwf` on GpSimd that started beside a running tap of 2.61 took 2.07, where it takes 0.63 alone (POOL load, cut, core 2, VectorE and then POOL):

```profile
1492.70 2.61 DVE L1364 SCALAR_TENSOR_TENSOR s_acc<-s_raw,s_vecs,s_acc 128x2308 f32<-128x2308 f32 x1
```

```profile
1493.72 2.07 POOL L1503 TENSOR_TENSOR s_xwf<-s_XB,s_wall 128x256 bf16<-128x256 bf16 x1 [1.60 <-PE ps_all L1181]
...
1508.22 0.63 POOL L1503 TENSOR_TENSOR s_xwf<-s_XB,s_wall 128x256 bf16<-128x256 bf16 x1
```

And the same 16 z matmuls take 3.61 or up to 6.5 from one walk to the next in one kernel, at times on one core and not on another.
